# Two small turning products ahead of the second gather half, down from the other bank, and one overflow block fetched before the expert loop

**Profile.** One profiled execution on the slowest core, in us unless ns is written; L12 is line 12 of the kernel. 1 busy time (PEld: TensorE's weight loads), 2 busy tenths in 40 slices (PEclk: granted clock), 3 DMA queues, 4 the chain that ended last, 5 costly groups with the idle time before them and its releaser, 6 DMA issues.

```text
span 1382.3 us, 17469 instructions
## 1 busy us (share of the span) xinstructions
PE 1318.6 (95%) x6548; PEld 679.9 (49%) x6548; DVE 379.5 (27%) x1157; ACT 351.0 (25%) x623; POOL 7.3 (1%) x31
## 2 busy tenths in 40 slices
PE   4998999999999999999997999999999999999996
PEld 1865445444544454454445746445444544544443
DVE  1395152222212222222214334222122222222123
ACT  2035131222222222222212212222222222222223
POOL 1000000000000000000000000000000000000000
PEclk9999989999999999999998998999999999999998
DMA  9997663999999999999997564699999999999992
GB/s 368 396 419 297 265 251 153 411 417 406 422 416 415 418 405 421 418 416 407 415 415 302 197 242 185 285 412 411 417 415 422 414 410 416 412 417 421 412 417 88
DMA packets 79800, 506.21 MB, mean 366 GB/s; under 512 B 8072, under 2 KB 9224, under 8 KB 23440
## 3 DMA queue, kind: packets, MB, share of 16 engines
q1 hardware_dynamic: 78880, 504.13, 89.1%
q10 hardware_dynamic: 880, 1.52, 0.3%
HBM read 504.57 MB, written 1.05 MB: 366 GB/s over the span
## 4 chain that ended last, share of the span: by engine, by line
PE 89%; DVE 6%; ACT 2%; DMA 2%; issue 0%; SPq 0%; DVEq 0%; ACTq 0%
PE PS L1221 32%; PE PS L1253 17%; PE PS L1204 10%; PE PS L1264 9%; PE PS L1191 4%; PE PS L1170 4%; DVE gates L1014 3%; PE PS L1348 2%; PE PS L1238 2%; DMA ring<-in_ada_w 2%; PE PS L1134 2%; PE PS L1378 1%; PE PS L1230 1%; PE PS L1297 1%; ACT hT L530 1%; PE PS L1277 1%
## 5 line engine op out<-in xcount | busy, mean ns | idle before, releaser
L1253 PE MATMUL PS<-ring,hidT 128*64 128x512 f32 x1024 | 233.8, 598 | 2.1 <-DVE hidT L923 2.1
L1221 PE MATMUL PS<-ring,xn 128*64 128x512 f32 x1024 | 226.8, 595 | 0.0
L1221 PE MATMUL PS<-ring,xg 128*64 128x512 f32 x1024 | 226.8, 595 | 0.0
L1204 PE MATMUL PS<-hot,xh 128*128 128x256 f32 x512 | 142.3, 311 | 6.3 <-DVE hot L880 4.7
L1221 PEld LDWEIGHTS PS<-ring,xn 128*64 128x64 f32 x1024 | 70.7, 137 | 130.3 <-issue 127.9
L1221 PEld LDWEIGHTS PS<-ring,xg 128*64 128x64 f32 x1024 | 70.7, 137 | 130.2 <-issue 127.9
L1204 PE MATMUL PS<-hot,xl 128*128 128x256 f32 x512 | 127.9, 282 | 0.0
L1253 PEld LDWEIGHTS PS<-ring,hidT 128*64 128x64 f32 x1024 | 67.8, 136 | 120.5 <-issue 109.6
L1204 PEld LDWEIGHTS PS<-hot,xh 128*128 128x128 f32 x512 | 98.1, 192 | 57.3 <-issue 49.2
L624 ACT ACTIVATE hid<-PS 128x256 f32<-128x256 f32 (+1 forms) x66 | 25.3, 384 | 344.5 <-PE PS L1221 333.5
L1264 PE MATMUL PS<-yh,hotT 128*128 128x512 f32 x264 | 105.2, 398 | 1.2 <-DVE yl L937 1.2
(11 more groups left out here) (208 smaller groups left out, 987.0 us busy)
## 6 DMA issues: line engine op xcount, KB each, us to landing
ring<-in_moe_w SPq DMA_DIRECT2D x402, 1024.0 KB, 10.3
ring<-in_ada_w SPq DMA_DIRECT2D x48, 1024.0 KB, 13.7
ring<-in_ev_w_in SPq DMA_DIRECT2D x10, 1024.0 KB, 15.6
ring<-in_sh_w SPq DMA_DIRECT2D x6, 1024.0 KB, 11.0
ring<-in_ev_w_out SPq DMA_DIRECT2D x4, 1024.0 KB, 11.8
ring<-in_od_w_in SPq DMA_DIRECT2D x4, 1024.0 KB, 17.6
ring<-in_od_w_out SPq DMA_DIRECT2D x4, 1024.0 KB, 14.3
x<-in_x SPq DMA_DIRECT2D x1, 1024.0 KB, 5.5
```

Of the source, the lines that this page charges most:

```text
L1204: ins = M(PS[:, 7, o:o + GW], half[:, c, k, :], hot[:, gp, c, :], start=(n == 0), stop=(n == 3))
L1221: ins = M(PS[rows, 6, :], xg[gp][:, k, tokens], w13[:, :, k, :], start=(k == 0), stop=(k == KD - 1))
L1253: ins = M(PS[rows, 4 + h, :], hidT[:, j, rows], slot_view(slots[2][0], 2)[:, j, h * 512:(h + 1) * 512], start=(j == 0), stop=(j == 1))
```

**Old kernel.**

- median of 3 runs: 1378.79 us
- lowest, highest: 1378.69, 1382.99 us
- profiled execution: 1384.06 us
- its span, first to last instruction: 1382.3 us
- TensorE busy: 1318.6 us, 95% of the span
- bytes moved: 506.21 MB, 366 GB/s over the span

**Computes.**

```python
idx, wts = route(xf, w_router, bias)            # 8 of 64 experts for each of 256 tokens
def body(acc, blk):                             # one block of slots of one expert e
    tok_b, w_b, e = blk
    xb = xpad[tok_b]                            # gather
    hb = jax.nn.silu(xb @ w1[e]) * (xb @ w3[e]) # up
    yb = (hb @ w2[e]).astype(jnp.float32) * w_b[:, None]   # down
    return acc.at[tok_b].add(yb), None          # scatter
```

**Patch.**

`turn` moves from behind `down` to just behind `turn_hidden`, ahead of the second gather half; it writes bank 4 instead of bank 7. `down` begins with bank 5, then waits for `turn_taken` (ScalarE's copy of the turning products), then does bank 4. ScalarE's queue follows: `turn_out` stands between the two `gather_out`. The waits for bank 7 that `turn` needed go away, also in the overflow loop.

The first overflow block of the list is loaded once, before SyncE's main loop, into the side slots (`load_more(l, 2, n, third)`). The overflow loop then takes two new blocks a trip and issues six loads; `trips` counts every second entry of the list. In later trips the third block's part of `hot` is zero.

```diff
@@ SyncE @@
+                sp.wait_ge(ctl_ready, l + 1)
+                sp.wait_ge(shared_used, 2 * l + 2)
+                third = sp.value_load(ctl[0:1, TAB_A:TAB_A + 1], min_val=0, max_val=E - 1)
+                for n in range(3):
+                    load_more(l, 2, n, third)
                 with sp.Fori(1, PAIRS // 2) as it:
                     for par in range(2):
                         load_pair(l, par, it)
-                sp.wait_ge(ctl_ready, l + 1)
...
-                    for j, n in ((2, 0), (2, 1), (0, 0), (0, 1), (1, 0), (1, 1), (2, 2), (0, 2), (1, 2)):
-                        if j == 2:
-                            sp.wait_ge(more_side_free[l], i + 1)
-                        else:
-                            sp.wait_ge((more_up_free if n < 2 else more_down_free)[l], i + 1)
...
+                    for j, n in ((0, 0), (0, 1), (1, 0), (1, 1), (0, 2), (1, 2)):
+                        sp.wait_ge((more_up_free if n < 2 else more_down_free)[l], i + 1)
+                        load_more(l, j, n, who[j])
@@ ScalarE @@
-                    for h in range(2):
-                        if to_come > 2:
-                            gather_out(f, pr * 2 + (5 + h), 1 - n // 2, 2 * (n % 2) + h)
+                    if to_come > 2:
+                        gather_out(f, pr * 2 + 5, 1 - n // 2, 2 * (n % 2))
                     if to_come == 1:
                         more_gather_out(f, 0, 0)
                     turn_out(f, pr)
+                    if to_come > 2:
+                        gather_out(f, pr * 2 + 6, 1 - n // 2, 2 * (n % 2) + 1)
                     y_high(f, pr)
@@ VectorE, overflow loop @@
                     dve.wait_ge(f.turn_filled, i + (PAIRS + 1))
+                    V.memset(hot[:, 0, :, 2 * MORE:TRIO * MORE].bitcast(F32), 0.0)
                     one_hot_more(f, entries)
@@ TensorE @@
             def down(f, experts, hidden_at):
...
-                for h in range(2):
+                for h in (1, 0):
+                    if h == 0:
+                        pe.wait_ge(f.turn_taken, hidden_at)
...
                     turn_hidden(f, pr + 1)
+                    if first:
+                        pe.wait_ge(ctl_ready, l + 1)
+                    if not gathers:
+                        pe.wait_ge(f.hot_ready, pr + 3)
+                    turn(f, n)
                     if gathers:
                         pe.wait_ge(f.gather_taken, pr * 2 + 5)
                         gather(f, 1 - gp, 2 * par + 1)
-                    if first:
-                        pe.wait_ge(ctl_ready, l + 1)
                     down(f, experts, pr + 1)
-                    if not gathers:
-                        pe.wait_ge(f.hot_ready, pr + 3)
-                    turn(f, n, 2 * PAIRS + 1 if last else pr * 2 + 6 if gathers else 2 * PAIRS)
...
                 with pe.Fori(0, trips) as i:
                     pe.wait_ge(f.gather_taken, i * 2 + (2 * PAIRS + 1))
-                    pe.wait_ge(f.turn_taken, i + PAIRS)
                     more_gather(f, 1)
```

More of the change, by code:

```diff
@@ L261, in trunk @@
         more_down_free = [sem(f"more{l}_down_free") for l in range(2)]
-        more_side_free = [sem(f"more{l}_side_free") for l in range(2)]
         more_landed = [[sem(f"more{l}_landed{s}") for s in range(3 * TRIO)] for l in range(2)]
@@ L396, in load_pair, with load_more @@
                                  ).then_inc(landed[s], 16)
+            def load_more(l, j, n, e):
+                sp.dma_start(ring[:, MORE_SLOT[3 * j + n], :],
+                             (w1, w3, w2)[n][l, bass.ds(e, 1)].rearrange("o (p k) n -> p (o k n)", p=P)
+                             ).then_inc(more_landed[l][3 * j + n], 16)
             def load(rows):
@@ L627, in turn_out @@
                 act.wait_ge(f.turn_filled, pr + (f.base + 1))
-                nc.scalar.copy(hotT[:, :, 0:width], PS[:, 7, :].rearrange("p (c n) -> p c n", c=TC)[:, :, 0:width]
+                nc.scalar.copy(hotT[:, :, 0:width], PS[:, 4, :].rearrange("p (c n) -> p c n", c=TC)[:, :, 0:width]
                                ).then_inc(f.turn_taken, 1)
@@ L891, in more_entries @@
             def more_entries(i):
-                return [(dve.value_load(ctl[0:1, bass.ds(i * TRIO + (TAB_E + j), 1)], min_val=0, max_val=E),
-                         dve.value_load(ctl[0:1, bass.ds(i * TRIO + (TAB_B + j), 1)], min_val=0, max_val=NMORE - 1))
-                        for j in range(TRIO)]
+                return [(dve.value_load(ctl[0:1, bass.ds(i * 2 + (TAB_E + 1 + j), 1)], min_val=0, max_val=E),
+                         dve.value_load(ctl[0:1, bass.ds(i * 2 + (TAB_B + 1 + j), 1)], min_val=0, max_val=NMORE - 1))
+                        for j in range(2)]
             def one_hot_more(f, entries):
@@ L1231, in turn_hidden, with turn @@
                 ins.then_inc(f.hidT_filled, 1)
-            def turn(f, n, gather_at, freed=None, width=TW):
-                pe.wait_ge(f.gather_taken, gather_at)
+            def turn(f, n, width=TW):
                 o = (n % 2) * P
                 for c in range(TC):
-                    ins = M(PS[:, 7, c * HB:c * HB + width], hot[:, n // 2, c, o:o + P], idw[:, n % 2, c, 0:width],
+                    ins = M(PS[:, 4, c * HB:c * HB + width], hot[:, n // 2, c, o:o + P], idw[:, n % 2, c, 0:width],
                             start=True, stop=True)
-                    if freed is not None and c == 0:
-                        ins.then_inc(freed, 1)
                 ins.then_inc(f.turn_filled, 1)
@@ L1288, in more_up @@
                     for n in range(2):
-                        pe.wait_ge(more_landed[f.layer][3 * j + n], i * 16 + 16)
+                        pe.wait_ge(more_landed[f.layer][3 * j + n], i * 16 + 16 if j < 2 else 16)
                 for k in range(KD):
@@ L1303, in more_down @@
                 for j in range(TRIO):
-                    pe.wait_ge(more_landed[f.layer][3 * j + 2], i * 16 + 16)
-                for h in range(2):
+                    pe.wait_ge(more_landed[f.layer][3 * j + 2], i * 16 + 16 if j < 2 else 16)
+                for h in (1, 0):
+                    if h == 0:
+                        pe.wait_ge(f.turn_taken, i + (PAIRS + 1))
                     for m in range(2):
@@ L1404, in pair @@
                         pe.wait_ge(f.gather_taken, pr * 2 + 4)
-                    up(f, gp, par * P, experts, more_side_free[l] if first else more_down_free[l] if last else None)
-                    if not first:
-                        pe.wait_ge(f.turn_taken, pr)
+                    up(f, gp, par * P, experts, more_down_free[l] if last else None)
                     if gathers:
@@ L1410, in pair @@
                             pe.wait_ge(f.hot_ready, pr + 4)
+                        else:
+                            pe.wait_ge(f.gather_taken, pr * 2 + 4)
                         gather(f, 1 - gp, 2 * par)
@@ L1441, in moe @@
                     scatter(f, i + PAIRS, more_up_free[l])
-                    turn(f, 0, i * 2 + (2 * PAIRS + 2), width=MTW)
+                    turn(f, 0, width=MTW)
                     turn_hidden(f, i + (PAIRS + 1))
                     more_down(f, i)
-                    pe.wait_ge(f.turn_taken, i + (PAIRS + 1))
                     pe.wait_ge(f.hot_ready, i + (PAIRS + 4))
-                    more_gather(f, 0, (more_down_free[l], more_side_free[l]))
+                    more_gather(f, 0, more_down_free[l])
                 scatter(f, trips + PAIRS)
```

31 lines of the change are left out of this document (15 added, 16 removed).

**Effect.** Change in run time: -1.5%.

The changed kernel takes 1358.26 us (median of 4 runs, 1357.04 to 1359.88) against 1378.74 us for the kernel before, run beside it (1377.54 to 1382.99): ratio 0.9847, 95% interval 0.9822 to 0.9872. The forecast was 1356.4 with a range of 1353 to 1366.

What follows compares the result with a forecast made beforehand. TensorE's queue was taken to bound the kernel, with transfers close behind; gains of 11.2 us a layer, 22.4 in two, came off the 1378.79 median, giving 1356.4 us, range 1353 to 1366.

Steps and rivals of the forecast that it cites:

- The mechanism: Expert loops: TensorE sets the pace, so what leaves its queue leaves the time if weights keep up; period 15.16 to 14.84.
- pairs 1 to 29: Regular pairs: 0.51 us leaves behind `down`, 0.19 returns in the new place; 0.32 a pair, 9.3 us a layer.
- pair 0: TensorE idles 0.81 us before the second gather half, for ScalarE; `turn` fits in, gaining the full 0.51 us.
- pair 30: TensorE waits 0.52 us for `hidT` before `down`; `turn` fits in there, gaining 0.51 us.
- pair 31: Without `turn` and the wait for ScalarE's copy out of bank 7, the overflow gather follows `down`: 0.91 us go.
- `turn` in its new place: Among full-width products the two turning products hold TensorE's queue 0.19 us, between 0.17 and the old 0.37.
- rival (b): Turning products keep their price, as shapes change or the wait splits `down`: 0.14 a pair, 12 us in all, 1366.8; chance 0.09.
- the tail: End of `down`: 0.14 us beyond its eight steps' 3.44, paid because the next product has another shape; expected to leave.
- The early block: Three loads before the main loop land near 244.5 us; no TensorE gain itself, but 7.5 us of transfer leave before `more_up`.
- Do the weights keep up?: Main loop's weight transfers: limit 14.8 us a pair, so 14.84, asking for 424 GB/s, fits; lead 5.7 us left.
- Rival (a): Transfers set the pace at 15.2 us a pair; gain 6.5 us a layer, 13 in all, 1365.8; chance 0.23.
- The wait inside `down`: New TensorE wait before the bank 4 half: ScalarE's copy is over by 410.3, needed at 412.5; cover 2.2 us, cost nothing.

Runs made afterwards that it cites:

- the doubled products: Changed kernel with each turning product issued twice in its new place, four in a row; loops 481.96 and 481.97 us, period 15.09.

**Why the prediction was right.**

**The mechanism.** TensorE's queue sets the pace and the transfers follow: right. The period came out at 14.85 for 14.84, `up` follows `down` by 3.48 us for 3.44, and no wait for weights appeared.

**The terms of the sum**, for a layer, from the timelines' starts:

| us saved | forecast | measured |
|---|---|---|
| pairs 1 to 29 | 9.3 | 439.83 - 430.75 = 9.08 |
| pair 0 | 0.51 | 14.45 - 13.97 = 0.48 |
| pair 30 | 0.51 | 13.85 - 13.33 = 0.52 |
| pair 31 | 0.91 | 18.10 - 17.16 = 0.94 |
| sum | 11.2 | 11.02 |

**The mis-sized term** is `turn` in its new place: 0.19 forecast, 0.26 by its own slot, 0.22 with what the gather behind gives back. I took it near, which show only the slot of `turn` and stop before the row that pays: there the transposes come next and hold longer. The kernel with `turn` ahead of the transposes showed it. The 0.26 lies outside the 0.15 to 0.2 that I had named as a sign of being right, on the way to the 0.37 of rival (b). What leaves was 0.53 (0.47 behind `down`, where the tail was 0.10 and not 0.14, and 0.06 in the untouched steps) instead of 0.51. That the errors nearly cancel, 0.31 a pair for 0.32, is luck.

**The early block.** "It is what keeps the rest from being late" was not needed: the move alone gives the same loops. It is close, though, since the cover of `more_up` fell from 4.6 us to 0.9 without it. The step that I left out is to carry the gain into the earlier trace rows: counted from the loop's start, TensorE comes to `more_up` 11.0 us earlier, and the sixth load only 7.3 (710.6 - 236.4 in the kernel with the move alone, 714.9 - 233.4 in before). I had the last landing of the early block at 244.5; it is 245.9.

**Do the weights keep up?** Yes, but only in part for the reason given. I read 14.8 us a pair as the limit and the holes of the earlier trace rows as a supply that TensorE meters. The second is right: when TensorE asked for more, in the same loop, the rate rose from 414 to 422, and fell to 418 where the doubled products asked for less (450 to 680 us). The limit is 14.91, above the forecast's 14.84, and the loop is through before the lead is used up. Rival (a) had the right shape with the wrong limit, 15.2. The Trainium skill page weighed there, "DMA: Bandwidth & Descriptors", section "Where 436 GB/s comes from", is nearer with the fabric's 435 GB/s than with the HBM side's 358 a core; no stretch of 8 us or more that I read passes 426. The Trainium skill's page "Perfetto Trace Analysis", section "Roofline", says that a core whose partner is idle can pull more than 358, up to about 435; 422 sustained agrees, and no run here had a second core at work.

**The wait inside `down`** never bites, as worked out. ScalarE's copy for `turn` in the pair above (timeline of after):

```profile
406.34 0.38 ACT L632 CAST hotT<-PS 128x264 fp32r<-128x264 f32 x1 [1.25 <-PE PS L1245]
```

It ends at 406.72; the bank 4 half starts in the middle of `down`, at 407.23 + 1.7 = 408.9. The cover is the 2.2 us of the forecast, and 30 of the 32 pairs have enough with the old order of the banks too, as the kernel with that order showed.

**The whole run.** The median fell by 20.5 us, the loops by 22.0. Three comparisons of kernels with equal loops gave 20.5, 23.8 (the move alone) and 24.3 (the changed kernel again). The difference lies outside the loops, where nothing was changed (last section). Taking the sum off the median of three runs was a choice that this spread of 5 us could have upset by itself.

**What to carry to other kernels.**

On an engine that sets the pace, look for short products that stand between two stretches of one shape: here two of them cost 0.53 us at such a place and 0.2 among products of their own width, and the work is the same. That the change of shape makes the price is read from these places; no run changed the shape alone. Price a move from the starts of the rows on both sides of the moved step, since what it saves in its own slot may be paid in the next one. And before the next such move, take work out on purpose to see where the transfers bind: this kernel is now 0.4% under that limit and lives on its lead, so a further cut of TensorE's work gives little unless bytes go too (0.93 us less a pair, some 29 us a layer, took only 2.7 us off a loop).

**What the runs showed of the hardware.**

**TensorE's clock between the loops.** The span outside the two loops was 405.2 to 412.5 us in eleven traces whose work there is all but the same. In these traces the part ahead of the first loop took 228.2 to 236.4 us, the part between the loops 143.8 to 147.0, and the part behind the second `more_up` 29.9 to 30.1. So most of the spread lies ahead of the first loop, and it goes with TensorE's clock: the mean granted clock there was 0.98 in the trace with the shortest part and 0.93 in the one with the longest. Between the loops, too, a part of it is the moment at which TensorE's clock comes back. After a stretch of 8 us in which TensorE was busy for 5.7 us, the next 8 us had this mean granted clock (the column before the DMA share); before, then after:

```profile
831.61:839.61 8.00, 7.53 (x26) 5.42 (x24) 4.86 (x36) 3.21 (x4) 0.00 (x0) 0.55 1.01 422
```

```profile
820.63:828.63 8.00, 7.52 (x38) 6.12 (x35) 4.96 (x37) 3.21 (x4) 0.00 (x0) 0.93 1.02 426
```

That is most of the stretch at 1.2 GHz in the one and at 2.4 GHz in the other, with 26 and 38 products done. The 64 products of the shared expert there (busy us, mean ns) took, before and after:

```profile
L1348 PE MATMUL PS<-hT,ring 128*128 128x256 f32 x64 | 16.0, 418 | 0.0
```

```profile
L1357 PE MATMUL PS<-hT,ring 128*128 128x256 f32 x64 | 14.0, 380 | 0.0
```

It is the same work, and the second trace of the changed kernel had the longer time again (16.0 us, 146.4 us between the loops). What decides the moment stays open; no run here was made for it.

**One core's transfers** from HBM to on-chip memory settle at 422 GB/s, 2.485 us for a block of 1 MiB, in all the kernels here whose TensorE asked for as much or more. What holds them there was not tested.
